# Feed-forward first products: one pass of sixteen 512-column matmuls over both halves of the contraction, then the sixteen 256-column ones

## The chip, the core and the metric

The program runs on one core of a Trainium2 chip. The metric is the device time of one execution in microseconds, as the median of several executions. TensorE (PE, with its weight loads as PEld), VectorE (DVE), ScalarE (ACT), GpSimd (POOL) and the DMA queue of SyncE (SP) run side by side and wait for one another through semaphores.

## The reference, cut to what matters

Two transformer blocks over 256 tokens of width 1024, all in float32. Four of their stages are feed-forward networks:

```python
def squared_relu_mlp(x, w_up, w_down):            # twice: 1024 -> 4096 -> 1024
    return jnp.square(jax.nn.relu(x @ w_up)) @ w_down

def swiglu(x, wg, wu, wd):                        # twice: 1024 -> 2816 -> 1024
    return (jax.nn.silu(x @ wg) * (x @ wu)) @ wd
```

The "first products" are x @ w_up, and x @ wg with x @ wu.

## The kernel before

Every float32 operand is split in two parts of a shorter float type, high and low, and a product is the sum of three: high by high, high by low, low by high. Weights come from HBM as loads of 128x2048 numbers (1 MB) into a ring of four slots. For each load ACT copies the high part into a part buffer (`split_high`, L299) and DVE subtracts it for the low part (`split_low`, L308; L331 and L341 are the same in halves). There are three part buffers beside one for early loads. The split of load n + 3 writes the buffer of load n, so ACT waits until TensorE has used load n: TensorE raises `load_used` with the last matmul that reads a load. TensorE waits for `low_ready` before it reads a load (`weights_here`, L352).

A feed-forward stage goes through its hidden width in chunks c: eight of 512 columns in the two plain networks (MLP), eleven of 256 columns of each of wg and wu in the two gated ones. The order on TensorE, in `feed_forward`, is up(0), then for each c: up(c+1) row group q = 0, up(c+1) row group q = 1, then down(c). Every up has two weight loads, one for each half of the contraction of 1024. down(c) has two loads in an MLP stage and one in a gated stage.

up(0) is done another way (`up_half_turned`). All later ones are `up_rows` (MLP; matmuls on L427 and L430) and `gated_rows` (gated; L452 and L455), and the change touches these two alone. Here the weights are the stationary operand. For a row group q there are two PSUM banks. A 512-column matmul multiplies a 128x128 tile of the high weights with the high and the low part of x at once (`K.xT_both`, 256 tokens each, into both halves of the bank); a 256-column matmul multiplies the low weights with the high part of x, into the first half of the bank. For each half of the contraction there are eight of the first kind and then eight of the second, so a row group is 8, 8, 8, 8.

Who waits for what. With the last matmul of q = 0 TensorE raises `filled`; with the last matmul of each half of q = 1 it raises `load_used`. ACT and DVE follow `steps()`, a written-out order. For the chunk c+1 it reads on ACT, in the gated stages: silu of chunk c, split of load up(c+1) first half + 2, copy of q = 0 out of PSUM (L727), high part of the hidden rows (L749), split of the load after (this is the one that waits for the first half's `load_used` of q = 1), copy of q = 1 (L727), split of the load after that (it waits for the second half's `load_used`). DVE does the low parts of the same splits and, between them, adds the two halves of the PSUM bank (L798), scales (L804), multiplies gate and up (L826) and makes the low part of the hidden rows (L831). The MLP stages do the same with fewer steps. In the last chunk of a gated stage (`last` in `steps()`) the load of the last down product is split in two halves (L331 on ACT; L341 on DVE, the second of which comes after the hidden rows of q = 1).

Of the kernel before, what the change touches and what calls it, by code (L numbers as in the profile page):

```python
# [27 lines left out]
P = 128  # L28
SEQ = 256
TT = SEQ // P  # L30
D = 1024
KT = D // P
BANK = 512
# [192 lines left out]
def parts_of(K, n):  # L226

    if K.slot_of[n] is None:
        return K.early_high[:, :], K.early_low[:, :]
    return K.wh[:, K.slot_of[n], :], K.wl[:, K.slot_of[n], :]  # L230
# [14 lines left out]
def joined(slot, k, width):  # L245
    return slot[:, 0:k * width].rearrange("p (k n) -> p k n", k=k)
# [24 lines left out]
def parted(K, n):  # L271

    return n - sum(1 for m in K.whole if m < n)
# [76 lines left out]
def weights_here(K, pe, n, half=1):  # L350

    pe.wait_ge(K.low_ready, 2 * parted(K, n) + 1 + half)  # L352
# [59 lines left out]
def rows_bank(q, j):  # L412

    return 6 - 2 * q + j


def up_rows(K, pe, c, q, first):

    nc = K.nc
    for half in range(2):  # L420
        w = [joined(x, KT // 2, BANK) for x in parts_of(K, first + half)]
        tiles = [(k, half * KT // 2 + k, j) for k in range(KT // 2) for j in range(2)]
        cols = lambda j: slice((2 * q + j) * P, (2 * q + j + 1) * P)
        for k, kk, j in tiles:
            if k % 2 == 0 and j == 0:
                weights_here(K, pe, first + half, k // 2)
            nc.tensor.matmul(K.psum[:, rows_bank(q, j), :].rearrange("p (a n) -> p a n", a=2), w[0][:, k, cols(j)],  # L427
                             K.xT_both[:, :, kk, :], start=kk == 0, stop=False)
        for k, kk, j in tiles:
            mm = nc.tensor.matmul(K.psum[:, rows_bank(q, j), 0:SEQ], w[1][:, k, cols(j)], K.xT[0][:, kk, :],  # L430
                                  start=False, stop=kk == KT - 1)
        if q == 1:
            mm.then_inc(K.load_used, 1)
        elif half == 1:
            mm.then_inc(K.filled.sem, 1)


def gated_bank(q, g):

    return 6 - 2 * q + g  # L440


def gated_rows(K, pe, q, first):

    nc = K.nc
    cols = slice(q * P, (q + 1) * P)
    for half in range(2):
        w = [x.rearrange("p (g k n) -> p k g n", g=2, k=KT // 2) for x in parts_of(K, first + half)]
        weights_here(K, pe, first + half)
        tiles = [(k, half * KT // 2 + k, g) for k in range(KT // 2) for g in range(2)]  # L450
        for k, kk, g in tiles:
            nc.tensor.matmul(K.psum[:, gated_bank(q, g), :].rearrange("p (a n) -> p a n", a=2), w[0][:, k, g, cols],  # L452
                             K.xT_both[:, :, kk, :], start=kk == 0, stop=False)
        for k, kk, g in tiles:
            mm = nc.tensor.matmul(K.psum[:, gated_bank(q, g), 0:SEQ], w[1][:, k, g, cols], K.xT[0][:, kk, :],  # L455
                                  start=False, stop=kk == KT - 1)
        if q == 1:
            mm.then_inc(K.load_used, 1)
        elif half == 1:
            mm.then_inc(K.filled.sem, 1)  # L460


def feed_forward(K, count, width, gated, tail, embedding=False, rows={}):
# [124 lines left out]
    def _(pe):  # L588
        def up(c, t):
            if c >= 1:  # L590
                if gated and c >= 2:
                    pe.wait_ge(K.gates_added.sem, gadd0 + TT * (c - 2) + t + 1)
                elif gated and t == 1:
                    pe.wait_ge(K.hidden_ready.sem, hid0 + TT)
                elif gated:
                    pass
                elif c >= 2:
                    pe.wait_ge(K.up_added.sem, added0 + TT * (c - 2) + t + 1)
                elif t == 1:
                    pe.wait_ge(K.act_took.sem, act0 + TT)  # L600
            if led and c == 0 and t == 0:
                return
            if c >= 1:
                if gated:
                    gated_rows(K, pe, t, up_load(c))
                else:
                    up_rows(K, pe, c, t, up_load(c))
                return
            for half in range(2):
                n = up_load(c) + half  # L610
                mm = up_half_turned(K, pe, up_bank(c, t), gated, n, half, t, x_high0 - 1 + half, x_low0 - 1 + half)
                if t == 1:
                    mm.then_inc(K.load_used, 1)
                elif half == 1:
                    mm.then_inc(K.filled.sem, 1)
# [4214 lines left out]
```

## Time and profile before

| | |
|---|---|
| time, median of 3 runs | 1152.89 us (1152.82 to 1153.05) |
| span of the profiled execution | 1151.4 us |
| PE busy | 1144.6 us (99%) |
| DVE, ACT, POOL busy | 803.3, 624.7, 44.3 us |
| matmuls on L452, L455, L427, L430 | 640, 640, 448, 448 |
| chunks done by `up_rows` and `gated_rows` | 14 and 20, two row groups each: 68 row groups |

The profiled execution's span runs from its first instruction to its last. The median of the runs is 1.5 us longer than that. Matmuls overlap, so a matmul's own duration is longer than the distance from its start to the next start; the starts are what is read here. The trace rounds to 10 ns in the timelines.

### The profile page before, as it was taken

What the parts mean: (1) busy time and instruction counts of PE and PEld (TensorE: products, weight loads), DVE (VectorE), ACT (ScalarE), POOL (GpSimd) and SP (SyncE); (2) the same over time, 40 slices, a digit from 0 to 9 for tenths busy, and PEclk for the clock granted to TensorE, in tenths of its full rate; (3) what the DMA queues carried; (4) which work ended last, traced back from release to release, by engine and by line L of the source; (5) the groups of instructions that cost most, each with busy time, mean ns of one, the idle gap of its engine ahead of it and who ended that gap; (6) DMA issues with size and microseconds to landing.
All of it is one profiled execution on the core that took longest, in us unless ns stands there. A gap on an engine that the chain in (4) does not pass through costs nothing.

```text
span 1151.4 us, 16803 instructions
## 1 busy us (share of the span) xinstructions
PE 1144.6 (99%) x6607; PEld 965.2 (84%) x6607; DVE 803.3 (70%) x1162; ACT 624.7 (54%) x953; POOL 44.3 (4%) x64
## 2 busy tenths in 40 slices
PE   9999999999999999999999999999999999999998
PEld 8888888888887788888888888888778788888887
DVE  6779655657888885565687665668788776565676
ACT  5555544444558644444546454456486765445564
POOL 2000000000000000000000000000103010000000
PEclk9999999999999999999999999999999999999999
DMA  8656565555654456656546555654653355655550
GB/s 274 229 208 222 171 209 187 178 196 203 210 164 138 157 207 200 199 164 215 186 164 201 183 180 187 208 193 132 208 185 111 114 206 164 204 191 191 169 181 37
DMA packets 120046, 210.82 MB, mean 183 GB/s; under 512 B 8400, under 2 KB 67104, under 8 KB 119968
## 3 DMA queue, kind: packets, MB, share of 16 engines
q1 hardware_dynamic: 119248, 209.09, 54.4%
q8 instruction: 53, 0.87, 0.3%
q10 hardware_dynamic: 720, 0.66, 0.2%
q14 instruction: 25, 0.20, 0.0%
HBM read 208.68 MB, written 1.05 MB: 182 GB/s over the span
## 4 chain that ended last, share of the span: by engine, by line
PE 97%; DMA 1%; ACT 1%; DVE 1%; issue 0%; ACTq 0%; DVEq 0%
PE psum L358 14%; PE psum L359 13%; PE psum L360 13%; PE psum L452 13%; PE psum L427 9%; PE psum L455 7%; PE psum L366 5%; PE psum L367 5%; PE psum L372 5%; PE psum L430 5%; PE psum L1694 1%; PE psum L1011 1%; PE psum L1732 1%; PE psum L1756 1%; DMA ring<-in_w_in 1%; DMA ring<-in_a_w_in 0%
## 5 line engine op out<-in xcount | busy, mean ns | idle before, releaser
L308 DVE TENSOR_TENSOR w_both<-ring,w_both 128x2048 fp32r<-128x2048 f32 x129 | 295.2, 2290 | 205.6 <-ACT w_both L299 205.6
L299 ACT ACTIVATE w_both<-ring 128x2048 fp32r<-128x2048 f32 x129 | 246.8, 1916 | 185.2 <-PE psum L360 135.3
L358 PE MATMUL psum<-w_both,hidT_high 128*128 128x512 f32 x432 | 168.6, 390 | 0.0
L360 PE MATMUL psum<-w_both,hidT_low 128*128 128x512 f32 x436 | 168.5, 387 | 0.0
L359 PE MATMUL psum<-w_both,hidT_high 128*128 128x512 f32 x432 | 168.5, 390 | 0.0
L452 PE MATMUL psum<-xT,w_both 128*128 128x512 f32 x640 | 159.9, 392 | 0.0
L452 PEld LDWEIGHTS psum<-xT,w_both 128*128 128x128 f32 x640 | 116.3, 189 | 21.7
L341 DVE TENSOR_TENSOR w_both<-ring,w_both 128x1024 fp32r<-128x1024 f32 (+4 forms) x97 | 115.4, 1214 | 9.8 <-ACT w_both L331 9.4
L331 ACT ACTIVATE w_both<-ring 128x1024 fp32r<-128x1024 f32 (+4 forms) x97 | 99.2, 1056 | 29.5 <-PE psum L360 9.6
L427 PE MATMUL psum<-xT,w_both 128*128 128x512 f32 x448 | 112.0, 392 | 0.0
L358 PE MATMUL psum<-w_both,xT 128*128 128x512 f32 (+4 forms) x252 | 95.9, 381 | 0.0
L360 PEld LDWEIGHTS psum<-w_both,hidT_low 128*128 128x128 f32 x436 | 81.5, 187 | 17.1
L358 PEld LDWEIGHTS psum<-w_both,hidT_high 128*128 128x128 f32 x432 | 81.2, 188 | 15.9
L359 PEld LDWEIGHTS psum<-w_both,hidT_high 128*128 128x128 f32 x432 | 81.2, 188 | 15.5
L427 PEld LDWEIGHTS psum<-xT,w_both 128*128 128x128 f32 x448 | 81.4, 189 | 15.2
L360 PE MATMUL psum<-w_both,xT 128*128 128x512 f32 (+4 forms) x252 | 92.6, 367 | 0.0
L455 PEld LDWEIGHTS psum<-xT,w_both 128*128 128x128 f32 x640 | 87.3, 190 | 6.2
L359 PE MATMUL psum<-w_both,xT 128*128 128x512 f32 (+4 forms) x252 | 92.3, 366 | 0.0
L455 PE MATMUL psum<-xT,w_both 128*128 128x256 f32 x640 | 89.2, 282 | 0.0
L727 ACT ACTIVATE arena<-psum 128x512 f32<-128x512 f32 x40 | 24.0, 599 | 85.5 <-PE psum L455 85.5
L430 PEld LDWEIGHTS psum<-xT,w_both 128*128 128x128 f32 x448 | 61.1, 190 | 4.4
L430 PE MATMUL psum<-xT,w_both 128*128 128x256 f32 x448 | 62.5, 282 | 0.0
(388 smaller groups left out, 1653.1 us busy)
## 6 DMA issues: line engine op xcount, KB each, us to landing
ring<-in_mlp_w_up SPq DMA_DIRECT2D x32, 1024.0 KB, 5.5
ring<-in_mlp_w_down SPq DMA_DIRECT2D x32, 1024.0 KB, 5.0
ring<-in_ffn_wg SPq DMA_DIRECT2D x44, 512.0 KB, 3.9
ring<-in_ffn_wu SPq DMA_DIRECT2D x44, 512.0 KB, 5.0
ring<-in_ffn_wd SPq DMA_DIRECT2D x22, 1024.0 KB, 5.0
ring<-in_ple_w_gate SPq DMA_DIRECT2D x12, 1024.0 KB, 5.0
ring<-in_w_in SPq DMA_DIRECT2D x10, 1024.0 KB, 5.2
ring<-in_a_w_in SPq DMA_DIRECT2D x8, 1024.0 KB, 9.9
```

Of the source, the lines that this page charges most:

```text
L299: K.nc.scalar.activation(parts_of(K, n)[0][:, 0:w], K.ring[:, n % SLOTS, 0:w], ACT.Copy).then_inc(K.high_ready, 2)
L308: K.nc.vector.tensor_tensor(low[:, 0:w], K.ring[:, n % SLOTS, 0:w], high[:, 0:w].bitcast(F32), ALU.subtract).then_inc(K.low_ready, 2)
L331: K.nc.scalar.activation(parts_of(K, n)[0][:, lo:hi], K.ring[:, n % SLOTS, lo:hi], ACT.Copy).then_inc(K.high_ready, 2 if lo == 0 and j == ...
L341: K.nc.vector.tensor_tensor(low[:, lo:hi], K.ring[:, n % SLOTS, lo:hi], high[:, lo:hi].bitcast(F32), ALU.subtract).then_inc(K.low_ready, 2 ...
L358: nc.tensor.matmul(out, x[0], w[0], start=start, stop=False)
L359: nc.tensor.matmul(out, x[0], w[1], start=False, stop=False)
L360: return nc.tensor.matmul(out, x[1], w[0], start=False, stop=stop)
L366: nc.tensor.matmul(out, x[0], w[0], start=start, stop=False)
L427: nc.tensor.matmul(K.psum[:, rows_bank(q, j), :].rearrange("p (a n) -> p a n", a=2), w[0][:, k, cols(j)], K.xT_both[:, :, kk, :], start=kk ...
L430: mm = nc.tensor.matmul(K.psum[:, rows_bank(q, j), 0:SEQ], w[1][:, k, cols(j)], K.xT[0][:, kk, :], start=False, stop=kk == KT - 1)
L452: nc.tensor.matmul(K.psum[:, gated_bank(q, g), :].rearrange("p (a n) -> p a n", a=2), w[0][:, k, g, cols], K.xT_both[:, :, kk, :], start=k ...
L455: mm = nc.tensor.matmul(K.psum[:, gated_bank(q, g), 0:SEQ], w[1][:, k, g, cols], K.xT[0][:, kk, :], start=False, stop=kk == KT - 1)
```

## The change

In `up_rows` and in `gated_rows` the loop over the two halves goes inside. A row group is now sixteen 512-column matmuls over both halves, and then the sixteen 256-column ones over both halves. The number and shape of the matmuls, the banks and the accumulation are unchanged. `weights_here` for the second half now stands behind eight matmuls in place of sixteen. For q = 1 the first half's `load_used` is raised by the eighth of the sixteen 256-column matmuls, the second half's by the last. `filled` for q = 0 is raised by the last matmul, as before.

```diff
 def gated_rows(K, pe, q, first):
     nc = K.nc
     cols = slice(q * P, (q + 1) * P)
-    for half in range(2):
-        w = [x.rearrange("p (g k n) -> p k g n", g=2, k=KT // 2) for x in parts_of(K, first + half)]
-        weights_here(K, pe, first + half)
-        tiles = [(k, half * KT // 2 + k, g) for k in range(KT // 2) for g in range(2)]
-        for k, kk, g in tiles:
-            nc.tensor.matmul(K.psum[:, gated_bank(q, g), :].rearrange("p (a n) -> p a n", a=2), w[0][:, k, g, cols],
-                             K.xT_both[:, :, kk, :], start=kk == 0, stop=False)
-        for k, kk, g in tiles:
-            mm = nc.tensor.matmul(K.psum[:, gated_bank(q, g), 0:SEQ], w[1][:, k, g, cols], K.xT[0][:, kk, :],
-                                  start=False, stop=kk == KT - 1)
-        if q == 1:
+    w = [[x.rearrange("p (g k n) -> p k g n", g=2, k=KT // 2) for x in parts_of(K, first + half)] for half in range(2)]
+    tiles = [(kk // (KT // 2), kk % (KT // 2), kk, g) for kk in range(KT) for g in range(2)]
+    for half, k, kk, g in tiles:
+        if k == 0 and g == 0:
+            weights_here(K, pe, first + half)
+        nc.tensor.matmul(K.psum[:, gated_bank(q, g), :].rearrange("p (a n) -> p a n", a=2), w[half][0][:, k, g, cols],
+                         K.xT_both[:, :, kk, :], start=kk == 0, stop=False)
+    for half, k, kk, g in tiles:
+        mm = nc.tensor.matmul(K.psum[:, gated_bank(q, g), 0:SEQ], w[half][1][:, k, g, cols], K.xT[0][:, kk, :],
+                              start=False, stop=kk == KT - 1)
+        if q == 1 and k == KT // 2 - 1 and g == 1:
             mm.then_inc(K.load_used, 1)
-        elif half == 1:
-            mm.then_inc(K.filled.sem, 1)
+    if q == 0:
+        mm.then_inc(K.filled.sem, 1)
```

`up_rows` changes in the same way.

## Rows read from the trace of the kernel before

**Rows 1.** The page: busy time by engine, and the chain by engine.
```profile
PE 1144.6 (99%) x6607; PEld 965.2 (84%) x6607; DVE 803.3 (70%) x1162; ACT 624.7 (54%) x953; POOL 44.3 (4%) x64
...
PE 97%; DMA 1%; ACT 1%; DVE 1%; issue 0%; ACTq 0%; DVEq 0%
```

**Rows 2.** Timeline of PE, a gated chunk: start us, length us, engine, line, operation.
```profile
657.00 1.98 PE L452 MATMUL psum<-xT,w_both 128*128 128x512 f32 x8
658.82 1.11 PE L455 MATMUL psum<-xT,w_both 128*128 128x256 f32 x8
659.77 2.00 PE L452 MATMUL psum<-xT,w_both 128*128 128x512 f32 x8
...
662.56 2.00 PE L452 MATMUL psum<-xT,w_both 128*128 128x512 f32 x8
...
668.15 0.40 PE L358 MATMUL psum<-w_both,hidT_high 128*128 128x512 f32 x1
```

**Rows 3.** Timeline of PE, 24 matmuls of 256 columns, then 512 columns.
```profile
86.41 0.28 PE L358 MATMUL psum<-w_both,xT 128*128 128x256 f32 x1
...
88.21 0.40 PE L366 MATMUL psum<-w_both,hidT_high 128*128 128x512 f32 x1
...
89.60 0.39 PE L366 MATMUL psum<-w_both,hidT_high 128*128 128x512 f32 x1
```

**Rows 4.** Timeline, first such chunk of the first gated stage: DVE, PE, PEld.
```profile
623.19 2.29 DVE L308 TENSOR_TENSOR w_both<-ring,w_both 128x2048 fp32r<-128x2048 f32 x1 [0.71 <-ACT w_both L299]
...
624.65 1.11 PE L455 MATMUL psum<-xT,w_both 128*128 128x256 f32 x8
...
625.53 0.30 PEld L452 LDWEIGHTS psum<-xT,w_both 128*128 128x128 f32 x2
```

**Rows 5.** Timeline, first such chunk of the first MLP stage: DVE and PE.
```profile
124.26 2.29 DVE L308 TENSOR_TENSOR w_both<-ring,w_both 128x2048 fp32r<-128x2048 f32 x1
...
126.09 1.11 PE L430 MATMUL psum<-xT,w_both 128*128 128x256 f32 x8
```

**Rows 6.** Timeline, first such chunk of the second MLP stage: DVE and PE.
```profile
414.39 2.29 DVE L308 TENSOR_TENSOR w_both<-ring,w_both 128x2048 fp32r<-128x2048 f32 x1
...
416.23 1.12 PE L430 MATMUL psum<-xT,w_both 128*128 128x256 f32 x8
```

**Rows 7.** Timeline, first such chunk of the second gated stage: DVE and PEld.
```profile
943.53 2.29 DVE L308 TENSOR_TENSOR w_both<-ring,w_both 128x2048 fp32r<-128x2048 f32 x1 [0.71 <-ACT w_both L299]
...
946.89 1.13 PEld L455 LDWEIGHTS psum<-xT,w_both 128*128 128x128 f32 x8
```

**Rows 8.** Timeline of ACT and DVE, the gated chunk of the second group.
```profile
665.64 1.92 ACT L299 ACTIVATE w_both<-ring 128x2048 fp32r<-128x2048 f32 x1 [1.67 <-PE psum L455]
...
667.66 2.29 DVE L308 TENSOR_TENSOR w_both<-ring,w_both 128x2048 fp32r<-128x2048 f32 x1 [2.44 <-ACT w_both L299]
...
670.93 2.28 DVE L308 TENSOR_TENSOR w_both<-ring,w_both 128x2048 fp32r<-128x2048 f32 x1
```

**Rows 9.** Timeline of DVE, the middle of an MLP chunk.
```profile
224.02 2.29 DVE L308 TENSOR_TENSOR w_both<-ring,w_both 128x2048 fp32r<-128x2048 f32 x1 [1.64 <-ACT w_both L299]
```

**Rows 10.** Timeline of PE, ACT and DVE, last chunk of the first gated stage.
```profile
773.30 1.98 PE L452 MATMUL psum<-xT,w_both 128*128 128x512 f32 x8
...
789.91 0.39 PE L358 MATMUL psum<-w_both,hidT_high 128*128 128x512 f32 x1
...
782.26 1.99 ACT L331 ACTIVATE w_both<-ring 128x1024 fp32r<-128x1024 f32 x2
784.64 0.60 ACT L727 ACTIVATE arena<-psum 128x512 f32<-128x512 f32 x1 [0.38 <-PE psum L455]
...
788.22 1.22 DVE L341 TENSOR_TENSOR w_both<-ring,w_both 128x1024 fp32r<-128x1024 f32 x1
```

**Rows 11.** Timeline of PE and DVE, last chunk of the second gated stage.
```profile
1112.33 0.39 PE L358 MATMUL psum<-w_both,hidT_high 128*128 128x512 f32 x1
...
1110.64 1.22 DVE L341 TENSOR_TENSOR w_both<-ring,w_both 128x1024 fp32r<-128x1024 f32 x1
```

More of the change, by code:

```diff
@@ L419, in up_rows @@
     nc = K.nc
-    for half in range(2):
[L421 to L427, printed above, removed]
-                             K.xT_both[:, :, kk, :], start=kk == 0, stop=False)
-        for k, kk, j in tiles:
-            mm = nc.tensor.matmul(K.psum[:, rows_bank(q, j), 0:SEQ], w[1][:, k, cols(j)], K.xT[0][:, kk, :],
-                                  start=False, stop=kk == KT - 1)
-        if q == 1:
+    w = [[joined(x, KT // 2, BANK) for x in parts_of(K, first + half)] for half in range(2)]
+    tiles = [(kk // (KT // 2), kk % (KT // 2), kk, j) for kk in range(KT) for j in range(2)]
+    cols = lambda j: slice((2 * q + j) * P, (2 * q + j + 1) * P)
+    for half, k, kk, j in tiles:
+        if k % 2 == 0 and j == 0:
+            weights_here(K, pe, first + half, k // 2)
+        nc.tensor.matmul(K.psum[:, rows_bank(q, j), :].rearrange("p (a n) -> p a n", a=2), w[half][0][:, k, cols(j)],
+                         K.xT_both[:, :, kk, :], start=kk == 0, stop=False)
+    for half, k, kk, j in tiles:
+        mm = nc.tensor.matmul(K.psum[:, rows_bank(q, j), 0:SEQ], w[half][1][:, k, cols(j)], K.xT[0][:, kk, :],
+                              start=False, stop=kk == KT - 1)
+        if q == 1 and k == KT // 2 - 1 and j == 1:
             mm.then_inc(K.load_used, 1)
-        elif half == 1:
-            mm.then_inc(K.filled.sem, 1)
+    if q == 0:
+        mm.then_inc(K.filled.sem, 1)
 def gated_bank(q, g):
@@ L446, in gated_rows @@
     cols = slice(q * P, (q + 1) * P)
-    for half in range(2):
-        w = [x.rearrange("p (g k n) -> p k g n", g=2, k=KT // 2) for x in parts_of(K, first + half)]
-        weights_here(K, pe, first + half)
-        tiles = [(k, half * KT // 2 + k, g) for k in range(KT // 2) for g in range(2)]
-        for k, kk, g in tiles:
-            nc.tensor.matmul(K.psum[:, gated_bank(q, g), :].rearrange("p (a n) -> p a n", a=2), w[0][:, k, g, cols],
-                             K.xT_both[:, :, kk, :], start=kk == 0, stop=False)
-        for k, kk, g in tiles:
-            mm = nc.tensor.matmul(K.psum[:, gated_bank(q, g), 0:SEQ], w[1][:, k, g, cols], K.xT[0][:, kk, :],
-                                  start=False, stop=kk == KT - 1)
-        if q == 1:
+    w = [[x.rearrange("p (g k n) -> p k g n", g=2, k=KT // 2) for x in parts_of(K, first + half)] for half in range(2)]
[4 more added lines that the diff above has]
+        nc.tensor.matmul(K.psum[:, gated_bank(q, g), :].rearrange("p (a n) -> p a n", a=2), w[half][0][:, k, g, cols],
+                         K.xT_both[:, :, kk, :], start=kk == 0, stop=False)
+    for half, k, kk, g in tiles:
+        mm = nc.tensor.matmul(K.psum[:, gated_bank(q, g), 0:SEQ], w[half][1][:, k, g, cols], K.xT[0][:, kk, :],
+                              start=False, stop=kk == KT - 1)
+        if q == 1 and k == KT // 2 - 1 and g == 1:
             mm.then_inc(K.load_used, 1)
-        elif half == 1:
-            mm.then_inc(K.filled.sem, 1)
+    if q == 0:
+        mm.then_inc(K.filled.sem, 1)
 def feed_forward(K, count, width, gated, tail, embedding=False, rows={}):
```

## The prediction

> **What bounds the kernel now.** I read the page first: TensorE is busy for 99% of the span, and 97% of the chain that ended last is TensorE [rows 1]. So time is won by closer matmul starts and lost where TensorE waits. Then I read TensorE's timeline by starts. Between 86.41 and 88.21 lie fifteen 256-column matmuls at 0.120 us from start to start [rows 3]. Eight 512-column matmuls at a chunk's start take 658.82 - 657.00 = 1.82, or 0.227 each [rows 2]. The change touches neither the count nor the shape of the matmuls. What it moves is, first, the places where TensorE passes from one width to the other, and second, two dates: when the second half's weights are needed, and when the first half's part buffer is given back. So the third view is the timeline of ACT and DVE beside TensorE, in an ordinary chunk and at both ends of a stage.
>
> **Part 1, fewer changes of width.** Before, a row group is 8, 8, 8, 8. In q = 0 the first half comes after 512-column work and takes 659.77 - 657.00 = 2.77. In q = 1 both halves come after 256s: 668.15 - 662.56 = 5.59, or 2.795 each [rows 2]. So 512s that follow 256s cost 0.025 to 0.03 more than 512s that follow 512s. Does this grow with the length of the 256 run? After a run of 24, six 512s take 89.60 - 88.21 = 1.39 in place of 6 x 0.227 = 1.36, which is 0.03 again [rows 3]. It doesn't grow. The first 256s after 512s come a little closer: 659.77 - 658.82 = 0.95 against 8 x 0.120 = 0.96 [rows 2]. Each row group loses one change each way, so it gains 0.028 - 0.008 = 0.020. The rows' rounding leaves 0.013 to 0.028. With 68 row groups that is -1.4 (-0.9 to -1.9).
>
> A rule of the Trainium skill speaks against this part. "TensorE: Matmul & The Clock Gate", section "Back-to-back issue gap", gives the start-to-start distance as a function of the column count alone; by it the same matmuls in another order cost the same, and this part would be 0. The rows above differ by what went before, so I take them, and keep 0 as a rival.
>
> **Part 2, second-half weights wanted sooner: the first chunks.** In q = 0 the second half's first matmul moves from 16 places after the chunk's start to 8, that is by eight 256s or 0.95 us. Its weights are ready when DVE ends the low part. In steady chunks that is early. In the first chunk of a stage DVE is still catching up, and behind the waiting weight load stands everything that TensorE has to do:
>
> - First gated stage: DVE ends at 623.19 + 2.29 = 625.48, and the weight load that waited starts at 625.53. The next one follows at 625.53 + 0.30 - 0.19 = 625.64, and as a weight load starts with the matmul before it, that is the true start of the second half [rows 4]. So from DVE's end to the matmul are 0.16 us. In the changed kernel the matmul is due where the 256s now begin, at 624.65. It starts at 625.64, 0.99 late; 0.04 of that is lost already today (625.60 would have been the place after eight 256s at 0.95). Cost 0.95.
> - First MLP stage: 124.26 + 2.29 + 0.16 = 126.71 against 126.09 [rows 5]. Cost 0.61, none of it lost today.
> - Second MLP stage: 414.39 + 2.29 + 0.16 = 416.84 against 416.23 [rows 6]. Cost 0.61.
> - Second gated stage: DVE ends at 945.82, the load is wanted at 946.89 [rows 7]. Cost nothing.
>
> Sum +2.17. If TensorE could start at DVE's end without the 0.16, it is 1.7. If after each wait the 512s also pay the 0.03 of Part 1, it is 2.26. TensorE makes up none of this later: the idle time that could absorb it is 1% of the span [rows 1].
>
> **Part 3, the first half's buffer given back later: ordinary chunks.** In q = 1 the release moves from the end of the first 8 + 8 to the eighth of the sixteen 256s. It used to stand one half (2.795) before the row group's end; now it stands 8 x 0.12 = 0.96 before it, 1.83 later. Behind it on ACT are queued: the split itself, the copy of q = 1 out of PSUM, and the next split. On DVE: the low part, the add and scale of q = 1, the next low part. SyncE's refill of the ring follows those low parts, and the slot is wanted a chunk later, so the DMA has over 10 us.
>
> In a gated chunk that starts at S, row group q = 0 now takes 5.54 and q = 1 5.57, so the up ends at S + 11.11 and the next chunk starts 24 x 0.227 + 0.03 later, at S + 16.57. ACT started its split 0.28 after the matmul behind the release started (665.64 against 662.56 + 2.795) [rows 2, 8], so now at S + 10.15 + 0.28 = S + 10.43. From there to the end of the second low part the trace has 670.93 + 2.28 - 665.64 = 7.57 [rows 8], which gives S + 18.00 and with 0.05 for the signal [rows 4] S + 18.05. TensorE wants to load the second half's first weights one matmul before its 9th, at S + 16.57 + 8 x 0.227 - 0.227 = S + 18.16. So this is covered, by 0.11 us, and nothing else covers it. I take 0. The first half's weights are ready at S + 10.43 + 2.02 + 2.29 = S + 14.74, with 1.8 to spare. In an MLP chunk the delayed load is the second of down: DVE's low part starts 0.49 before the up ends, as in the gated chunk, now 1.8 later. It ends at 224.02 + 1.8 + 2.29 = 228.1 [rows 9], and TensorE comes to it after 24 matmuls of down, at 224.02 + 0.49 + 5.46 = 229.97. Cost nothing.
>
> **Part 4, the same in the last chunk of a gated stage.** Here the delayed split is that of the last down product, and it stands on ACT ahead of the copy of q = 1. Before, ACT began it at 782.26, not held by TensorE, and the copy at 784.64 [rows 10]. Now it can't start before 773.30 + 10.43 = 783.73; the two halves take 1.99, and the copy follows at about 785.62, 0.98 later (ACT's instructions overlap by some 0.1). All that hangs on the copy moves with it: add, scale, silu, product, the hidden rows, and behind them on DVE the second half of the low part, from 788.22 to 789.20, ending at 790.42. With 0.16 TensorE starts at 790.58. It is due at 789.91 - 0.04 = 789.87 [rows 10]. Cost 0.71. In the second gated stage: 1110.64 + 0.98 + 1.22 + 0.16 = 1113.00 against 1112.33 - 0.04 = 1112.29 [rows 11]. Cost 0.71. Sum +1.42 (1.1 without the 0.16, 1.5 with 0.03 more each). The MLP stages have no such end: their last up is followed by a whole down of 48 matmuls.
>
> **The sum.** -1.4 + 2.17 + 0 + 1.42, and 0.07 for the half of what the 512s may pay after five waits: +2.3 us. The profiled execution's span is 1151.4, the median 1152.89; the 1.5 between them lies outside the span and the change doesn't touch it. So the span becomes 1153.7 and the time 1152.89 + 2.3 = 1155.2.
>
> **The rivals.**
>
> - The saving of Part 1 isn't there, because the distance depends on the columns alone, or because the 0.03 moves elsewhere. Against it are two sorts of rows. Without it: 1152.89 + 3.66 = 1156.6.
> - The margin of 0.11 in ordinary gated chunks doesn't hold: ACT or DVE runs a little slower, or the wait needs more lead. It decides at 0.11 us. The chain from release to the second half's weights then sets the period of 18 chunks, and each 0.1 us beyond costs 1.8: about 1157.0. For it: the margin is the smallest in the kernel. Against it: the same instructions follow one another on ACT and DVE in the same order as now, and nothing new runs beside them.
> - The other side: no wait is felt, since TensorE catches up at a stage's end, where it would otherwise wait for DVE's and ACT's tail work. It decides if each of the five waits is followed by idle time of the same size before the next stage. Then only Part 1 is left: 1151.5. Halfway, 1153.5. Against it: the 97% [rows 1].
>
> **How the numbers follow.** The forecast has 0.60 (its own range 1154.6 to 1155.8), no saving 0.12, the broken margin 0.15, absorbed waits wholly or in part 0.13. The range 1153.6 to 1156.9 leaves out the whole absorption and the far end of the broken margin. A measurement of this kernel tells about 0.2% from no change, that is 2.3 us or 1155.2, which is just where the forecast stands. So of its 0.60 about half counts as slower and half as the same; with the two dearer rivals slower has 0.55, with the absorbed waits the same has 0.41, and 0.04 is left for faster.
>
> **What would show it.** Right: in q = 0 and q = 1 sixteen 512s spaced 0.227 and sixteen 256s in 1.91, a chunk's up of 11.11 in place of 11.15; a gap of 0.6 to 1.0 us in TensorE's starts behind the eighth 512 in the first chunk of three stages and none in the second gated one; a gap of 0.7 ahead of the last down product's second part in both gated stages; the second half's weights in ordinary gated chunks ready some 0.1 us ahead of use. Wrong: a gap in every gated chunk (margin), or no gap at the stage ends.

## The result, and the profile after

The changed kernel takes 1155.26 us (median of 15 runs, 1154.88 to 1155.62) against 1152.89 (15 runs, 1152.54 to 1153.55): a ratio of 1.0021, interval 1.0013 to 1.0028, or 2.37 us more. The forecast was 1155.2. The span of the profiled execution is 1153.4 us against 1151.4. The granted clock of every run, before, after and in the experiments, was 0.999 or 1.0 of full speed (the 2.4 GHz level).

The page, busy time by engine and the chain by engine:

```profile
PE 1144.6 (99%) x6607; PEld 965.0 (84%) x6607; DVE 803.1 (70%) x1162; ACT 621.0 (54%) x953; POOL 44.7 (4%) x64
...
PE 94%; DVE 2%; ACT 2%; DMA 1%; issue 1%; ACTq 0%; DVEq 0%
```

TensorE has the same matmuls and the same busy time as before. But the chain passes 94% through it in place of 97%, and twice as much through DVE and ACT [rows 1]: TensorE now waits for them somewhere. Where, the view of waits says (engine and line, who is waited for, us in total, times, longest). These three rows are new:

```profile
PEld psum L358 <- DVE w_both L341: 1.7, 2, 0.8
PEld psum L426 <- DVE w_both L308: 1.5, 2, 0.8
...
PEld psum L451 <- DVE w_both L308: 1.1, 1, 1.1
```

Two waits at the start of the MLP stages (L426), one at the start of a gated stage (L451), two at the end of the gated stages (L358): five. In the changed kernel the 512s of the MLP and gated networks stand on L426 and L451, the 256s on L429 and L454; lines further down are one lower than before.

**An ordinary gated chunk**, timeline of PE (start us, length us), to be set beside [rows 2]:

```profile
658.34 3.79 PE L451 MATMUL psum<-xT,w_both 128*128 128x512 f32 x16
661.97 2.08 PE L454 MATMUL psum<-xT,w_both 128*128 128x256 f32 x16
663.88 3.82 PE L451 MATMUL psum<-xT,w_both 128*128 128x512 f32 x16
667.53 2.08 PE L454 MATMUL psum<-xT,w_both 128*128 128x256 f32 x16
669.45 0.40 PE L358 MATMUL psum<-w_both,hidT_high 128*128 128x512 f32 x1
...
674.91 2.43 PE L451 MATMUL psum<-xT,w_both 128*128 128x512 f32 x10
```

The up takes 669.45 - 658.34 = 11.11 in place of 668.15 - 657.00 = 11.15 [rows 2], and nothing is missing between the groups. The same chunk on ACT and DVE, and on PE's weight loads:

```profile
668.77 1.91 ACT L299 ACTIVATE w_both<-ring 128x2048 fp32r<-128x2048 f32 x1 [3.48 <-PE psum L454]
...
674.05 2.29 DVE L308 TENSOR_TENSOR w_both<-ring,w_both 128x2048 fp32r<-128x2048 f32 x1
...
674.69 3.59 PEld L451 LDWEIGHTS psum<-xT,w_both 128*128 128x128 f32 x16
```

ACT waits for the 256s now, and starts at S + 10.43 (668.77 - 658.34), as worked out. DVE ends at 676.34, so the second half's first weight load could start at 676.39. Its place is eight steps after the first, 674.69 + 8 x 0.227 = 676.50. It is early by 0.11, the margin of Part 3, and the sixteen weight loads run through.

**The start of the first gated stage**, PE and PEld, beside [rows 4]:

```profile
623.25 1.98 PE L451 MATMUL psum<-xT,w_both 128*128 128x512 f32 x8
625.95 2.12 PE L451 MATMUL psum<-xT,w_both 128*128 128x512 f32 x8 [0.73 <-DVE w_both L308]
...
625.95 1.69 PEld L451 LDWEIGHTS psum<-xT,w_both 128*128 128x128 f32 x8 [1.15 <-DVE w_both L308]
...
623.61 2.29 DVE L308 TENSOR_TENSOR w_both<-ring,w_both 128x2048 fp32r<-128x2048 f32 x1 [0.71 <-ACT w_both L299]
```

The eight 512s of the second half are held until DVE has made their low part, at 623.61 + 2.29 = 625.90. The load's place was 623.25 - 0.22 + 8 x 0.227 = 624.85; it starts at 625.95, 1.10 late. Both MLP stages show the same (PE, beside [rows 5, 6]), and the second gated stage doesn't: its sixteen 512s stand in one group.

```profile
123.95 1.98 PE L426 MATMUL psum<-xT,w_both 128*128 128x512 f32 x8
126.27 2.11 PE L426 MATMUL psum<-xT,w_both 128*128 128x512 f32 x8 [0.34 <-DVE w_both L308]
...
416.78 2.14 PE L426 MATMUL psum<-xT,w_both 128*128 128x512 f32 x8 [0.34 <-DVE w_both L308]
...
947.05 3.79 PE L451 MATMUL psum<-xT,w_both 128*128 128x512 f32 x16
```

**The end of the first gated stage**, ACT, DVE, PE and PEld, beside [rows 10]. The chunk starts at 774.35 here, 1.05 later than before:

```profile
784.76 2.01 ACT L331 ACTIVATE w_both<-ring 128x1024 fp32r<-128x1024 f32 x2 [1.37 <-PE psum L454]
786.67 0.58 ACT L726 ACTIVATE arena<-psum 128x512 f32<-128x512 f32 x1
...
790.23 1.22 DVE L341 TENSOR_TENSOR w_both<-ring,w_both 128x1024 fp32r<-128x1024 f32 x1
...
791.50 0.50 PE L358 MATMUL psum<-w_both,hidT_high 128*128 128x512 f32 x1 [0.42 <-DVE w_both L341]
...
791.61 0.19 PEld L359 LDWEIGHTS psum<-w_both,hidT_high 128*128 128x128 f32 x1
```

ACT's split used to start at 782.26 without a wait for TensorE [rows 10]. Now it waits for it, the copy comes behind it at 786.67, and the second half of the low part comes at 790.23 in place of 788.22. TensorE gets the last down's weights too late.

**Where the 2.37 us went.** Take the start of the same matmul in both traces and subtract, after minus before. This runs from -0.33 (the matmuls from some 10 us on, far ahead of anything that the change touches, lie 0.33 earlier in this one trace) to 2.06 at the end, 2.39 in all:

| stretch (a chunk ends where the next one starts) | shift at its end, us | step |
|---|---|---|
| up to the first MLP stage | -0.33 | |
| first chunk, MLP 1 | 0.27 | +0.60 |
| six more chunks | 0.03 | -0.04 each |
| first chunk, MLP 2 | 0.66 | about +0.61 |
| six more chunks | 0.42 | -0.04 each |
| first chunk, gated 1 | 1.38 | +0.96 |
| eight more chunks | 1.06 | -0.04 each |
| last chunk, gated 1 | 1.75 | +0.69 |
| attention and the rest between | 1.75 | 0 |
| first nine chunks, gated 2 | 1.39 | -0.04 each |
| last chunk, gated 2 | 2.06 | +0.67 |

### The profile page after: what moved, and what is told of

It reads as the page before. It is cut to its first block, busy times and chain, and to the rows that moved or that the text cites. A ratio compares the mean times of both kernels' runs of the same rounds, so it can differ in the third digit from the quotient of the medians.

```text
span 1153.4 us, 16803 instructions
## 1 busy us (share of the span) xinstructions
PE 1144.6 (99%) x6607; PEld 965.0 (84%) x6607; DVE 803.1 (70%) x1162; ACT 621.0 (54%) x953; POOL 44.7 (4%) x64
## 3 DMA queue, kind: packets, MB, share of 16 engines
HBM read 208.68 MB, written 1.05 MB: 182 GB/s over the span
## 4 chain that ended last, share of the span: by engine, by line
PE 94%; DVE 2%; ACT 2%; DMA 1%; issue 1%; ACTq 0%; DVEq 0%
PE psum L358 13%; PE psum L360 13%; PE psum L359 13%; PE psum L451 12%; PE psum L426 9%; PE psum L454 6%; PE psum L429 5%; PE psum L366 4%; PE psum L367 4%; PE psum L372 4%; PE psum L1693 1%; PE psum L1010 1%; PE psum L1731 1%; DVE w_both L308 1%; PE psum L1755 1%
## 5 line engine op out<-in xcount | busy, mean ns | idle before, releaser
L358 PE MATMUL psum<-w_both,hidT_high 128*128 128x512 f32 x432 | 168.8, 391 | 0.8 <-DVE w_both L341 0.8
L360 PE MATMUL psum<-w_both,hidT_low 128*128 128x512 f32 x436 | 168.6, 387 | 0.0
L359 PE MATMUL psum<-w_both,hidT_high 128*128 128x512 f32 x432 | 168.5, 390 | 0.0
L451 PE MATMUL psum<-xT,w_both 128*128 128x512 f32 x640 | 152.6, 390 | 0.7 <-DVE w_both L308 0.7
L451 PEld LDWEIGHTS psum<-xT,w_both 128*128 128x128 f32 x640 | 118.8, 188 | 25.0 <-DVE w_both L308 1.1
L426 PE MATMUL psum<-xT,w_both 128*128 128x512 f32 x448 | 107.3, 391 | 0.7 <-DVE w_both L308 0.7
L426 PEld LDWEIGHTS psum<-xT,w_both 128*128 128x128 f32 x448 | 83.0, 188 | 18.1 <-DVE w_both L308 1.5
L358 PE MATMUL psum<-w_both,xT 128*128 128x512 f32 (+4 forms) x252 | 95.9, 381 | 0.0
L358 PEld LDWEIGHTS psum<-w_both,hidT_high 128*128 128x128 f32 x432 | 81.2, 188 | 17.5 <-DVE w_both L341 1.7
L360 PEld LDWEIGHTS psum<-w_both,hidT_low 128*128 128x128 f32 x436 | 81.5, 187 | 17.2
L359 PEld LDWEIGHTS psum<-w_both,hidT_high 128*128 128x128 f32 x432 | 81.2, 188 | 15.5
L360 PE MATMUL psum<-w_both,xT 128*128 128x512 f32 (+4 forms) x252 | 92.6, 367 | 0.0
L359 PE MATMUL psum<-w_both,xT 128*128 128x512 f32 (+4 forms) x252 | 92.3, 366 | 0.0
L454 PEld LDWEIGHTS psum<-xT,w_both 128*128 128x128 f32 x640 | 82.1, 191 | 3.1
L454 PE MATMUL psum<-xT,w_both 128*128 128x256 f32 x640 | 83.0, 283 | 0.0
L429 PEld LDWEIGHTS psum<-xT,w_both 128*128 128x128 f32 x448 | 57.4, 191 | 2.2
L429 PE MATMUL psum<-xT,w_both 128*128 128x256 f32 x448 | 58.1, 283 | 0.0
```

The lines of the kernel that those rows point to most:

```text
L358: nc.tensor.matmul(out, x[0], w[0], start=start, stop=False)
L359: nc.tensor.matmul(out, x[0], w[1], start=False, stop=False)
L360: return nc.tensor.matmul(out, x[1], w[0], start=False, stop=stop)
L429: mm = nc.tensor.matmul(K.psum[:, rows_bank(q, j), 0:SEQ], w[half][1][:, k, cols(j)], K.xT[0][:, kk, :], start=False, stop=kk == KT - 1)
```

## The experiments

The theory: two things move the time. Fewer changes of width on TensorE save 0.02 us in each of 68 row groups, and the two moved dates cost five waits. The rivals were that the order of widths saves nothing, that the margin in ordinary gated chunks doesn't hold, and that waits are absorbed before the stage ends. All experiments write the order of a row group as passes of eight matmuls, (0, half) for the 512s of a half and (1, half) for its 256s:

```python
EACH = ((0, 0), (1, 0), (0, 1), (1, 1))      # the kernel before
LONG = ((0, 0), (0, 1), (1, 0), (1, 1))      # the change
TURN = ((0, 0), (1, 0), (1, 1), (0, 1))
```

Every difference below is between medians. For the first four experiments it is taken against the kernel before in the same series (1152.99), and set beside the changed kernel's +2.37. The last four are given as what they lie above the changed kernel's own 1155.26, which was not measured again beside them; the kernel before was at 1153.14 and 1152.94 there in place of 1152.89.

**The saving without the dates.** The second half is turned round, its 256s first. There are as few changes of width as in the change, and both dates stay where they were.

```diff
-                    gated_rows(K, pe, t, up_load(c))
+                    gated_rows(K, pe, t, up_load(c), TURN)
-                    up_rows(K, pe, c, t, up_load(c))
+                    up_rows(K, pe, c, t, up_load(c), TURN)
```

> A row group runs first half 512s, first half 256s, second half 256s, second half 512s. It has as few changes of width as the changed kernel (one run of sixteen 256s per row group), but the second half's weights are wanted, and the first half's buffer is given back, at the dates of the kernel before. If the waits of the changed kernel come from those two dates alone, only the saving of 68 x 0.020 us is left: 1152.89 - 1.4 = 1151.5 us (0.9988 of the kernel before), and no gap in TensorE's starts at the stages' ends. Rival (distance depends on the columns alone, no saving): 1152.9 us.

Measured: 1151.72 us (1151.19 to 1152.11), ratio 0.9988, interval 0.9979 to 0.9997. That is -1.27, or 0.0187 per row group. PE in a gated chunk:

```profile
655.66 1.98 PE L470 MATMUL psum<-xT,w_both 128*128 128x512 f32 x8
657.47 2.08 PE L467 MATMUL psum<-xT,w_both 128*128 128x256 f32 x16
659.38 3.82 PE L470 MATMUL psum<-xT,w_both 128*128 128x512 f32 x16
663.04 2.08 PE L467 MATMUL psum<-xT,w_both 128*128 128x256 f32 x16
664.95 2.00 PE L470 MATMUL psum<-xT,w_both 128*128 128x512 f32 x8
...
672.23 1.07 PE L470 MATMUL psum<-xT,w_both 128*128 128x512 f32 x4
```

From chunk to chunk are 672.23 - 655.66 = 16.57, as in the changed kernel, and none of the three rows of waits is there. So the saving of Part 1 exists and was -1.3. It doesn't depend on the dates, and this order is quicker than both kernels (by 0.1% than the kernel before).

The order also changes how often TensorE passes between the high and the low weights. The down products speak against that as the cause: they have one width, their moving operand goes from the high weights (L358) to the low ones (L359) and back (L360), and the starts stay 0.22 to 0.23 apart (kernel before):

```profile
672.26 0.39 PE L358 MATMUL psum<-w_both,hidT_high 128*128 128x512 f32 x1
672.48 0.39 PE L359 MATMUL psum<-w_both,hidT_high 128*128 128x512 f32 x1
672.71 0.39 PE L360 MATMUL psum<-w_both,hidT_low 128*128 128x512 f32 x1
```

**The first chunks without the earlier date.** The changed kernel, but q = 0 of each stage's first such chunk in the old order.

```diff
-                    gated_rows(K, pe, t, up_load(c))
+                    gated_rows(K, pe, t, up_load(c), EACH if c == 1 and t == 0 else LONG)
```

and the same for `up_rows`.

> The changed kernel, but with the order of before (8, 8, 8, 8) in row group q = 0 of the first such chunk of each of the four stages. Theory: the three waits behind the eighth 512 go, 0.95 + 0.61 + 0.61 = 2.17 us, less 4 x 0.02 of the saving: 1155.26 - 2.1 = 1153.2 us. Rival (the wait is only put off, to the second half's weights of the next chunk or to the stage's end): 1155.3 us.

Measured: 1153.29 us (1152.87 to 1153.58), ratio 1.0002, interval 0.9993 to 1.0011: +0.30 against the kernel before. The waits at the start of the stages are gone; of the three rows one is left:

```profile
PEld psum L358 <- DVE w_both L341: 1.7, 2, 0.8
```

So the three early waits were worth 2.37 - 0.30 = 2.07, and 0.08 more for the four row groups that lost their saving here: 2.15, against 2.17 in Part 2.

**The last chunks without the later date.** The changed kernel, but q = 1 of each gated stage's last chunk in the old order.

```diff
-                    gated_rows(K, pe, t, up_load(c))
+                    gated_rows(K, pe, t, up_load(c), EACH if c == count - 1 and t == 1 else LONG)
```

> The changed kernel, but with the order of before in row group q = 1 of the last chunk of each stage, so that the last down product's split may start as early as before. Theory: the two gaps of 0.71 us ahead of the last down product's second part go, less 4 x 0.02: 1155.26 - 1.3 = 1153.9 us. Rival (the tail of the stage waits for DVE in any case): 1155.3 us.

Measured: 1154.07 us (1153.62 to 1154.46), ratio 1.0009, interval 0.9999 to 1.0018: +1.08. Here the row of L358 is gone and the two others are left:

```profile
PEld psum L439 <- DVE w_both L308: 1.5, 2, 0.8
PEld psum L470 <- DVE w_both L308: 1.1, 1, 1.1
```

(L439 and L470 are the 512s of this kernel.) The two waits at the ends were worth 2.37 - 1.08 = 1.29, and 0.04 for two row groups: 1.33, against 1.42 in Part 4. The interval overlaps that of the changed kernel (from 1.0013), so here the trace decides: against the kernel before, the two last chunks are 0.03 and 0.02 shorter in place of 0.69 and 0.67 longer, 1.41 in all where the medians have 1.29. The three parts measured alone give -1.27 + 2.15 + 1.33 = +2.21, within 0.2 of the whole; each difference rests on medians of runs that spread over some 0.8.

**Twice as many changes of width.** The kernel before, with each half as four 512s, four 256s, four 512s, four 256s; the dates stay.

```diff
+QUARTERS = tuple((low, half, ks) for half in range(2) for ks in ((0, 1), (2, 3)) for low in range(2))
...
+        for k in ks:
...
-                    gated_rows(K, pe, t, up_load(c))
+                    gated_rows(K, pe, t, up_load(c), QUARTERS)
```

> The kernel before with twice as many changes of width: each half is four 512s, four 256s, four 512s, four 256s. Dates of weights and releases are those of before. If a change from 256 to 512 columns and back costs 0.02 us (0.016 where only four 512s follow), 2 x 68 more of them cost 2.1 to 2.8 us: 1155.0 to 1155.7 us. Rival (distance depends on the columns alone): 1152.9 us.

Measured: 1155.32 us (1155.07 to 1155.66), ratio 1.002, interval 1.0011 to 1.0029: +2.33 for 136 more pairs of changes, 0.017 each. PE, start of a gated chunk:

```profile
657.89 1.07 PE L473 MATMUL psum<-xT,w_both 128*128 128x512 f32 x4
658.80 0.64 PE L470 MATMUL psum<-xT,w_both 128*128 128x256 f32 x4
659.27 1.09 PE L473 MATMUL psum<-xT,w_both 128*128 128x512 f32 x4
660.20 0.63 PE L470 MATMUL psum<-xT,w_both 128*128 128x256 f32 x4
```

Four 512s take 0.91 after 512s (658.80 - 657.89) and 0.93 after 256s (660.20 - 659.27). The rival that the distance depends on the columns alone falls.

**The margin of Part 3, measured.** The forecast took the 0.11 us in ordinary gated chunks as covered and no more. How much is there, and what does it cost beyond? Here the release of the first half's buffer comes 1, 2, 4 or 7 matmuls of 256 columns later in q = 1 of the eighteen gated chunks that aren't the last, which is 0.12, 0.24, 0.48 and 0.84 us; all else is the changed kernel.

```diff
+                if q == 1 and later and half == 1 and low and 2 * k + g == later - 1:
+                    mm.then_inc(K.load_used, 1)
...
-                    gated_rows(K, pe, t, up_load(c))
+                    gated_rows(K, pe, t, up_load(c), LONG, 1 if c < count - 1 else 0)
```

with 1, 2, 4 or 7 as `later`.

> The changed kernel, but in the gated stages' chunks (all but the last) the first half's buffer is given back one 256-column matmul later, 0.12 us. The margin found in the changed kernel is 0.11 us, so each of 18 chunks should lose some 0.01 us: 1155.3 to 1155.7 us. If the margin is really larger, 1155.3; if the wait needs more lead than I think, each chunk loses up to 0.12: up to 1157.4 us.

Measured: 1155.92 us (1155.71 to 1156.49), ratio 1.0024, interval 1.0015 to 1.0034: 0.66 above the changed kernel, 0.037 per chunk. That is more than the margin of 0.11 gives (at most 1155.7), and far less than a wait for the whole 0.12 (1157.4).

> As the run before, two 256-column matmuls later, 0.24 us. Theory: 0.24 - 0.11 = 0.13 us lost in each of 18 chunks, 1155.26 + 2.3 = 1157.6 us. Rival (nothing hangs on this date in ordinary chunks): 1155.3 us.

Measured: 1156.21 us (1155.85 to 1156.41), ratio 1.0027, interval 1.0017 to 1.0037: 0.95 above, 0.053 per chunk. The expectation (1157.6) missed: twice the margin was used up, and almost nothing came of it. In this kernel TensorE's weight load does wait in every such chunk, as the weight loads of one chunk and the row of waits show; the period (674.99 - 658.38) is 16.61 and not 16.57 + 0.13:

```profile
658.15 1.77 PEld L470 LDWEIGHTS psum<-xT,w_both 128*128 128x128 f32 x8
660.10 1.67 PEld L470 LDWEIGHTS psum<-xT,w_both 128*128 128x128 f32 x8 [0.17 <-DVE w_both L308]
...
658.38 3.82 PE L470 MATMUL psum<-xT,w_both 128*128 128x512 f32 x16
...
674.99 3.38 PE L470 MATMUL psum<-xT,w_both 128*128 128x512 f32 x14
...
PEld psum L470 <- DVE w_both L308: 4.3, 19, 1.1
```

The ninth weight load has its place at 658.15 + 8 x 0.227 = 659.97 and starts at 660.10, 0.13 late, and the matmuls hardly notice.

> As the run before, seven 256-column matmuls later, 0.84 us. Theory: 0.84 - 0.11 = 0.73 us lost in each of 18 chunks, 1155.26 + 13.1 = 1168.4 us, and a gap of 0.73 us behind the eighth 512 of q = 0 in each of them. Rival (part of the delay is taken up by idle time on ACT and DVE): less than 1162 us.

Measured, in one run: 1166.96 us, 11.7 above, 0.65 per chunk. This expectation (1168.4) missed as well, and on the same side. Weight loads and matmuls of the same chunk:

```profile
658.73 1.77 PEld L470 LDWEIGHTS psum<-xT,w_both 128*128 128x128 f32 x8
661.27 1.70 PEld L470 LDWEIGHTS psum<-xT,w_both 128*128 128x128 f32 x8 [0.77 <-DVE w_both L308]
...
658.95 1.98 PE L470 MATMUL psum<-xT,w_both 128*128 128x512 f32 x8
...
676.18 1.98 PE L470 MATMUL psum<-xT,w_both 128*128 128x512 f32 x8
```

The period is 676.18 - 658.95 = 17.23, and the load is 661.27 - 660.55 = 0.72 late.

These three gave a new reading. A weight load normally starts one matmul, 0.227, before its own matmul; but one that is late is followed by its matmul after 0.11 [rows 4]. So it can be 0.227 - 0.11 = 0.12 late before its matmul is. And a load that is late at all widens the matmuls behind it, by some 0.04 on the mean. This reading was put to a new number, four matmuls later:

> In the gated chunks except each stage's last, the first half's release is raised by the twelfth of the sixteen 256s in place of the eighth: 4 x 0.12 = 0.48 us later. The reading formed after the releases 0.12, 0.24 and 0.84 later: a weight load may come 0.11 + 0.12 = 0.23 after its place before its matmul is late, and a late one costs 0.04 more in the 512s behind it. Per chunk 0.48 - 0.23 + 0.04 = 0.29, over 18 chunks 5.2, so 1155.26 + 5.2 = 1160.5. The margin as the prediction had it (0.11, with nothing behind it): 0.37 per chunk, 6.7 in all, 1161.9. Nothing felt: 1155.3. The period of a chunk would be 16.86 by the first reading and 16.94 by the second.

Measured: 1160.63 us (1160.44 to 1160.69), ratio 1.0066, interval 1.0046 to 1.0085: 5.37 above, 0.298 per chunk. The new reading had 1160.5, the margin of the forecast 1161.9. The chunk:

```profile
658.63 1.77 PEld L470 LDWEIGHTS psum<-xT,w_both 128*128 128x128 f32 x8
660.82 1.70 PEld L470 LDWEIGHTS psum<-xT,w_both 128*128 128x128 f32 x8 [0.41 <-DVE w_both L308]
...
658.86 4.10 PE L470 MATMUL psum<-xT,w_both 128*128 128x512 f32 x16
...
675.73 4.07 PE L470 MATMUL psum<-xT,w_both 128*128 128x512 f32 x16
```

Period 16.87, expected 16.86. All four beside each other, each the mean of the 18 chunks; the loss once from the medians above 1155.26, and once from the starts in the trace against the changed kernel's trace, where no second series comes in:

| release later by, us | load late by, us | lateness - 0.12, not below 0, + 0.04 | per chunk, medians | per chunk, traces |
|---|---|---|---|---|
| 0.12 | 0.01 | 0.04 | 0.037 | 0.034 |
| 0.24 | 0.13 | 0.05 | 0.053 | 0.044 |
| 0.48 | 0.37 | 0.29 | 0.298 | 0.293 |
| 0.84 | 0.73 | 0.65 | 0.65 | 0.659 |

What the 0.04 is made of, matmul by matmul (start to start in ns, from the traces, in the same chunk of each; 226 to 227 is the undisturbed distance):

```
before, the 512s after a run of 256s:              234 235 229 232 231 227 226
release 0.12 later, from the 9th 512 of q = 0 on:  236 228 233 231 226 227 227
release 0.24 later, the same:                      251 231 231 236 228 233 230
release 0.48 later, after the wait:                236 229 232 231 227 226 227
changed kernel, the same place:                    226 227 227 226 227 227 226
release 0.48 later, in 12 of the 18 chunks:        240 235 234 235 225 230 236
```

In the chunk of the first five rows it looks like the pattern that Part 1 saved: after a weight load that started late, whether it waited for DVE or stood behind a 256, the next four or five 512s are 1 to 9 ns wider (the first, 251, holds what the matmul itself came late). In other chunks the same load is followed by wider steps (one of them narrower) up to the last of the eight 512s, as in the last row (to within 1 ns). So the toll isn't one figure: it is 0.02 in some chunks and up to 0.05 in others. That it has the same cause as the saving of Part 1 is suggested by the distances and not shown.

## Why the prediction was right, point by point

**Part 1, fewer changes of width: -1.4 forecast, -1.27 measured** in the order that has this saving alone, 0.0187 in place of 0.020 per row group. The Trainium skill's page "TensorE: Matmul & The Clock Gate", section "Back-to-back issue gap", gives the distance by the column count, with no term for the matmul before. By it this part would have been 0, and the changed kernel, as an estimate, at 1156.6. The runs speak against it twice: -1.27 with half the changes, +2.33 with twice as many.

**Part 2, the first chunks: +2.17 forecast.** The trace has +0.60, +0.61 and +0.96, 2.17 in all, each with 0.04 of the saving in it; undoing this part alone gave 2.15. (126.71 - 126.09 is 0.62 and not the 0.61 of the working.) The sum of DVE's end and 0.16 was the right rule: DVE's end to the weight load 0.05, the load to its matmul 0.11. The second gated stage had no wait, as said.

**Part 3, ordinary gated chunks: 0 forecast, 0 measured.** All 18 give their -0.04 and show no wait, and DVE is 0.11 ahead, as worked out. (The next chunk's start as added up, S + 11.11 + 24 x 0.227 + 0.03, is S + 16.59; the S + 16.57 that was used is what the trace has, 674.91 - 658.34. And the first half's weight load has 1.6 to spare, not 1.8, as it is wanted one matmul before S + 16.57.) But the margin was mis-sized by its meaning. The forecast counted from the place of the weight load and held that each 0.1 beyond costs 1.8 us in all. The runs put the point at which the matmul itself is late 0.12 further out, at 0.23, and beyond it the slope is as said (0.48 to 0.84 us: 0.352 per chunk for 0.36). In between lies a toll of 0.02 to 0.05 per chunk, which the forecast had only as half of 0.03 behind long waits. The ordinary chunks of the changed kernel have neither, so the sum didn't suffer. With twice the margin that was reckoned, the rival that it breaks deserved less than its 0.15.

**Part 4, the ends of the gated stages: +1.42 forecast.** The trace has +0.69 and +0.67 with 0.04 of saving in each, so 1.44 for the waits; undoing it alone gave 1.33 by the medians, and 1.41 + 0.04 in the trace. Each step of the chain stands where it was put: with the chunk's start at 774.35, the split was due at 784.78 (784.76 in the trace), the copy at 786.67 (786.67), the second low part at 789.20 + 1.05 = 790.25 (790.23), and the matmul at 790.58 + 1.05 = 791.63 (791.61).

**The sum.** -1.4 + 2.17 + 0 + 1.42 + 0.07 = +2.3 against +2.37. The saving was 0.13 smaller than put. The 0.07 for wider 512s behind the waits took half of 0.03 each; behind the early waits the trace has the whole of it (231, 231, 235, 229, 232 and 231 ns in the first gated chunk, 0.03 over). The other terms agree within 0.1, which is as far as medians tell, since the runs of one kernel spread over some 0.8. So the mechanism of each part and the size of the large terms are borne out; that the time lies within 0.1 of the forecast, with two small terms off by 0.13 and some 0.07 the same way, is in part luck. Absorbed waits fell: after each wait the shift stays, and only the -0.04 of later chunks takes it back; in the stages between the two gated ones it stays at 1.75. The span grew by 2.0 and the median by 2.37, in part since the matmuls of the changed kernel's profiled execution lie 0.33 earlier from some 10 us on, ahead of anything that the change touches.

## What to carry to other kernels

A reordering that brings instructions of one kind together also moves the dates at which its operands are wanted and its buffers come free. Cost those dates at the ends of a stage, where the producers have no lead, and not only in the steady chunk: here the closer matmuls gained 1.27 us and five waits at the starts and ends of stages took 3.5. Then look for an order that has the same neighbours without the dates: turning the second half of each row group round gave the saving alone and left both dates where they were.

## What was not expected of the hardware

- The slack of a weight load has two parts. With 512-column matmuls it starts 0.227 us ahead of its matmul, but 0.11 is enough. A load that was 0.01 late cost 0.034 us on the mean and one that was 0.13 late 0.044; beyond 0.12, from 0.37 to 0.73, each us of lateness cost about one (0.293 to 0.659).
- The wider distances after a run of 256-column matmuls (234, 235, 229, 232, 231 ns against 226.7) and after a weight load that waited (236, 228, 233, 231 in some chunks, 240, 235, 234, 235, 225, 230, 236 in others) look alike. Where the load had to wait long it starts only 0.11 ahead of its matmul; but the load that was only 0.01 late shows wider steps too. Why so small a delay costs four or more wider steps, and why chunks differ, no run here tells.
